# Forty attention stages and a few weight pieces at other places in the order of a fused attention block

### What is the reference?

```python
h = rmsnorm(x, norm_gain)
q_a, k_a, v_a, z_a, q_b, k_b, v_b, z_b, g_a, g_b = split(h @ w_in)       # D_MODEL 2048
att_a = chunked_relbias_attention(q_a, k_a, v_a, rel_bias_a)              # 16 heads of 64, 9 chunks of 64 keys
att_b = sliding_window_sink_gqa(q_b, k_b, v_b, t5_bias, sinks_b)          # 16 heads of 64, 2 kv heads, 2 chunks
u_a = (silu(z_a) * att_a) @ w_branch_a
u_b = (silu(z_b) * att_b) @ w_branch_b
mixed = sigmoid(g_a) * u_a + sigmoid(g_b) * u_b
return rmsnorm(x + mixed @ w_out, final_gain)
```

### What was edited?

STEPS gets another order around own groups 1, 11, 13 and 14, branch B's blocks 0 and 3 and branch A's block 1; two of branch A's late pieces change places (A_TICKS); about forty stages stand behind other pieces or quarters. Number, size and kind of pieces, stages and instructions stay. One wait is added ahead of the turn of branch B's values, as that turn now comes before the first group's. The diff, cut:

```diff
@@ -105,15 +105,16 @@
 EARLY_PIECES = 3
 MID = OWN_PIECES // 2
 STEPS = [
-    *kv_steps(0, 0, ("own", 1, 0, 4)), *kv_steps(0, 1, ("own", 1, 4, 8)), *kv_steps(1, 0, ("own", 2)),
+    *kv_steps(0, 0, ("own", 1, 0, 3)), *kv_steps(0, 1, ("own", 1, 3, 8)), *kv_steps(1, 0, ("own", 2)),
...
-    *kv_steps(6, 0, ("own", 9, 0, 4)), *kv_steps(6, 1, ("own", 9, 4, 8)), *kv_steps(7, 0, ("own", 10)),
-    *kv_steps(7, 1, ("bb", 0, 0, 4), ("own", 11, 0, 4)), *kv_steps(8, 0, ("own", 11, 4, 8), ("bb", 1, 0, 4)),
-    *kv_steps(8, 1, ("own", 12)), *kv_steps(9, 0, ("bb", 2, 0, 4), ("own", 13, 0, 4)),
-    *kv_steps(9, 1, ("own", 13, 4, 8), ("ba", 0, 0, 3)), *kv_steps(10, 0, ("bb", 3, 0, 4), ("own", 14, 0, 4)),
-    *kv_steps(10, 1, ("own", 14, 4, 8), ("ba", 1, 0, 3)), *kv_steps(11, 0, ("own", 15, 0, 5)),
+    *kv_steps(6, 0, ("own", 9, 0, 4)), *kv_steps(6, 1, ("own", 9, 4, 8)),
+    *kv_steps(7, 0, ("own", 10), ("bb", 0, 0, 2)), *kv_steps(7, 1, ("bb", 0, 2, 4), ("own", 11, 0, 3)),
+    *kv_steps(8, 0, ("own", 11, 3, 8), ("bb", 1, 0, 4)), *kv_steps(8, 1, ("own", 12)),
+    *kv_steps(9, 0, ("bb", 2, 0, 4), ("own", 13, 0, 4)), *kv_steps(9, 1, ("own", 13, 4, 8), ("ba", 0, 0, 3)),
+    *kv_steps(10, 0, ("bb", 3, 0, 3), ("own", 14, 0, 1), ("bb", 3, 3, 4), ("own", 14, 1, 7), ("ba", 1, 0, 1)),
+    *kv_steps(10, 1, ("own", 14, 7, 8), ("ba", 1, 1, 3)), *kv_steps(11, 0, ("own", 15, 0, 5)),
     *kv_steps(11, 1, ("own", 15, 5, 8))]
 AT_STEPS = len(HEAD)
 AT = {step: AT_STEPS + n for n, step in enumerate(STEPS)}
@@ -121,7 +122,7 @@
 assert len(AT) == len(STEPS) == 2 * len(TILES) + OWN_PIECES * (len(GROUPS) - 1) + 4 * BR_PIECES + EARLY_BLOCKS * EARLY_PIECES
 
 
-A_TICKS = [(2, 0), (2, 2), (2, 4), (3, 0), (0, 6), (1, 6), (3, 2), (3, 4), (2, 6), (3, 6)]
+A_TICKS = [(2, 0), (3, 0), (2, 2), (2, 4), (0, 6), (1, 6), (3, 2), (3, 4), (2, 6), (3, 6)]
 A_DONE = [A_TICKS.index((r, BKT - OWN_KT)) for r in range(OUT_BLOCKS)]
 BRANCH_TICKS = len(A_TICKS)
...
-    put(("kv", 0, 0), 0, ("own_out", 0), *[("v_first", t) for t in range(SPAN)])
-    put(("own", 1), 3, ("own_turn", 0))
-    put(("kv", 0, 1), 1, ("vb_turn",))
-    put(("kv", 0, 1), 2, ("kb_split",))
+    put(("kv", 0, 0), 0, *[("v_first", t) for t in range(SPAN)])
+    put(("kv", 0, 0), 1, ("own_out", 0))
+    put(("kv", 0, 0), 3, ("vb_turn",))
+    put(("own", 1), 1, ("kb_split",))
     put(("kv", 0, 1), 3, ("kv_out", 0))
+    put(("own", 1), 5, ("own_turn", 0))
     put(("own", 1), 7, ("k_split", 0))
...
     put(("own", 4), 0, ("gated_hi", A, 0), ("b_scores", 0), ("own_turn", 3))
     put(("own", 4), 2, ("b_exp", 0))
-    put(("own", 4), 3, ("values", A, 1))
-    put(("own", 4), 5, ("b_turn", 0), ("k_split", 2))
-    put(("kv", 3, 0), 0, ("values", B, 0), ("gated_lo", A, 0))
-    put(("kv", 3, 0), 1, ("a_scores", 2, 0))
+    put(("own", 4), 4, ("values", A, 1))
+    put(("own", 4), 5, ("b_turn", 0))
+    put(("own", 4), 6, ("k_split", 2))
+    put(("kv", 3, 0), 0, ("values", B, 0))
...
-    put(("kv", 10, 0), 0, ("ba_out", 0))
-    put(("bb", 3), 0, ("own_out", 13))
-    put(("own", 14), 5, ("bb_out", 3), ("kv_out", 10))
-    put(("own", 14), 6, ("gated_hi", A, 6))
-    put(("ba", 1), 2, ("k_split", 7))
+    put(("ba", 0), 2, ("ba_out", 0))
+    put(("bb", 3), 1, ("own_out", 13))
+    put(("bb", 3), 3, ("bb_out", 3))
+    put(("ba", 1), 0, ("kv_out", 10))
+    put(("kv", 10, 1), 2, ("gated_hi", A, 6))
+    put(("own", 14), 7, ("k_split", 7))
     put(("kv", 11, 0), 0, ("ba_out", 1))
-    put(("kv", 11, 0), 3, ("own_out", 14))
-    put(("own", 15), 2, ("a_scores", 7, 0), ("gated_lo", A, 6))
+    put(("kv", 11, 0), 3, ("gated_lo", A, 6))
+    put(("own", 15), 0, ("own_out", 14))
+    put(("own", 15), 2, ("a_scores", 7, 0))
     put(("own", 15), 3, ("a_exp", 7, 0))
-    put(("own", 15), 4, ("a_turn", 7, 0), ("a_scores", 7, 1))
-    put(("kv", 11, 1), 0, ("a_exp", 7, 1))
-    put(("kv", 11, 1), 2, ("a_turn", 7, 1))
+    put(("own", 15), 4, ("a_scores", 7, 1), ("a_turn", 7, 0), ("a_exp", 7, 1))
+    put(("kv", 11, 1), 1, ("a_turn", 7, 1))
     put(("kv", 11, 1), 3, ("kv_out", 11))
     put(("own", 15), 5, ("v_turn", 7))
-
-    branch = {0: [("own_out", 15), ("values", A, 7)], 1: [("gated_hi", A, 7), ("gated_lo", A, 7)], 4: [("u_out", 0)],
-              5: [("u_out", 1)], 6: [("mix_turn", 0)], 8: [("mix_turn", 1)]}
-    out = {3: [("u_out", 2)], 8: [("u_out", 3)], 12: [("mix_turn", 2)], 15: [("mix_turn", 3)]}
+    put(("own", 15), 7, ("values", A, 7))
+
+    branch = {1: [("gated_hi", A, 7), ("own_out", 15), ("gated_lo", A, 7)], 3: [("u_out", 0)],
+              5: [("mix_turn", 0), ("u_out", 1)], 8: [("mix_turn", 1)]}
+    out = {4: [("u_out", 2)], 9: [("u_out", 3)], 12: [("mix_turn", 2)], 15: [("mix_turn", 3)]}
     for r, done in enumerate(OUT_DONE):
         if r == OUT_PARTS - 1:
             out.setdefault(done, []).append(("y_base",))
...
@@ -976,6 +980,7 @@
                 elif name == "vb_turn":
                     wait_turn(s)
                     pe.wait_ge(kv_taken, 2)
+                    pe.wait_ge(v_first_ready, SPAN)
                     for j in range(2):
                         cols = slice(B_KEYS + WINDOWS[j].start, B_KEYS + WINDOWS[j].stop)
                         mm = nc.tensor.transpose(T[:, j * P:(j + 1) * P], kv_row[:, cols], ident[:, :])
```

More of the change, by code:

```diff
@@ L216, in stage_table @@
     head[HEAD.index(("kvb", 3))] = [("kv_b_out",)]
-    put(("kv", 0, 0), 0, ("own_out", 0), *[("v_first", t) for t in range(SPAN)])
-    put(("own", 1), 3, ("own_turn", 0))
-    put(("kv", 0, 1), 1, ("vb_turn",))
-    put(("kv", 0, 1), 2, ("kb_split",))
+    put(("kv", 0, 0), 0, *[("v_first", t) for t in range(SPAN)])
+    put(("kv", 0, 0), 1, ("own_out", 0))
+    put(("kv", 0, 0), 3, ("vb_turn",))
+    put(("own", 1), 1, ("kb_split",))
     put(("kv", 0, 1), 3, ("kv_out", 0))
+    put(("own", 1), 5, ("own_turn", 0))
     put(("own", 1), 7, ("k_split", 0))
     put(("kv", 1, 0), 0, ("own_out", 1))
-    put(("own", 2), 2, ("own_turn", 1), ("a_scores", 0, 0))
-    put(("own", 2), 3, ("a_exp", 0, 0))
+    put(("kv", 1, 0), 2, ("a_scores", 0, 0))
+    put(("own", 2), 2, ("own_turn", 1))
+    put(("own", 2), 4, ("a_exp", 0, 0))
     put(("own", 2), 7, ("a_scores", 0, 1))
[L228 to L231, removed]
+    put(("kv", 1, 1), 1, ("a_turn", 0, 0))
+    put(("kv", 1, 1), 2, ("own_out", 2))
+    put(("kv", 1, 1), 3, ("a_exp", 0, 1), ("kv_out", 1))
     put(("own", 3), 0, ("k_split", 1))
@@ L235, in stage_table @@
     put(("own", 3), 3, ("a_exp", 1, 0))
-    put(("kv", 2, 0), 0, ("values", A, 0))
-    put(("kv", 2, 0), 1, ("a_turn", 1, 0), ("a_scores", 1, 1))
+    put(("kv", 2, 0), 1, ("values", A, 0), ("a_turn", 1, 0))
     put(("kv", 2, 0), 3, ("own_turn", 2))
-    put(("kv", 2, 1), 0, ("a_exp", 1, 1))
-    put(("kv", 2, 1), 1, ("own_out", 3))
+    put(("own", 3), 4, ("a_scores", 1, 1))
+    put(("kv", 2, 1), 1, ("a_exp", 1, 1), ("own_out", 3))
     put(("kv", 2, 1), 2, ("a_turn", 1, 1))
@@ L244, in stage_table @@
     put(("own", 4), 2, ("b_exp", 0))
-    put(("own", 4), 3, ("values", A, 1))
-    put(("own", 4), 5, ("b_turn", 0), ("k_split", 2))
-    put(("kv", 3, 0), 0, ("values", B, 0), ("gated_lo", A, 0))
-    put(("kv", 3, 0), 1, ("a_scores", 2, 0))
+    put(("own", 4), 4, ("values", A, 1))
+    put(("own", 4), 5, ("b_turn", 0))
+    put(("own", 4), 6, ("k_split", 2))
+    put(("kv", 3, 0), 0, ("values", B, 0))
+    put(("kv", 3, 0), 1, ("a_scores", 2, 0), ("gated_lo", A, 0))
     put(("kv", 3, 0), 2, ("a_exp", 2, 0), ("own_out", 4))
@@ L250, in stage_table @@
     put(("kv", 3, 0), 3, ("values", B, 1))
[L251 to L254, removed]
+    put(("own", 5), 0, ("a_turn", 2, 0), ("gated_hi", A, 1))
+    put(("own", 5), 1, ("a_scores", 2, 1), ("gated_lo", A, 1))
+    put(("own", 5), 3, ("own_turn", 4))
+    put(("kv", 3, 1), 1, ("a_exp", 2, 1))
     put(("kv", 3, 1), 3, ("a_turn", 2, 1))
@@ L256, in stage_table @@
     put(("own", 5), 4, ("kv_out", 3))
[L257 to L265, removed]
@@ L266, in stage_table @@
-    put(("own", 7), 1, ("values", A, 3))
+    put(("own", 5), 5, ("values", A, 2))
+    put(("own", 5), 6, ("gated_hi", B, 0))
+    put(("own", 5), 7, ("gated_hi", A, 2), ("k_split", 3))
+    put(("kv", 4, 0), 1, ("gated_lo", B, 0), ("own_out", 5))
+    put(("kv", 4, 0), 2, ("gated_lo", A, 2))
+    put(("kv", 4, 0), 3, ("a_scores", 3, 0))
+    put(("own", 6), 1, ("own_turn", 5))
+    put(("own", 6), 4, ("a_exp", 3, 0))
+    put(("own", 6), 7, ("a_turn", 3, 0))
+    put(("kv", 4, 1), 0, ("a_scores", 3, 1))
@@ L267, in stage_table @@
+    put(("kv", 4, 1), 1, ("a_exp", 3, 1))
+    put(("kv", 4, 1), 2, ("kv_out", 4), ("own_out", 6))
+    put(("own", 7), 0, ("a_turn", 3, 1))
     put(("own", 7), 2, ("k_split", 4))
+    put(("kv", 5, 0), 3, ("values", A, 3))
     put(("own", 7), 4, ("gated_hi", A, 3))
-    put(("own", 7), 5, ("own_turn", 6), ("a_scores", 4, 0))
+    put(("own", 7), 5, ("a_scores", 4, 0), ("own_turn", 6))
     put(("own", 7), 7, ("own_out", 7))
+    put(("kv", 5, 1), 0, ("kv_out", 5))
```

(40 more changed lines are left out.)

### What does the profiler show before the change?

The page is one execution under the profiler, slowest core; times in us unless marked ns, Lnnn a source line. Parts: engine busy times, 40 slices in busy tenths (PEclk is TensorE's granted clock), DMA queues, the critical chain, the costliest instruction groups (busy, mean ns, idle before and its releaser), DMA issues.

```text
span 565.5 us, 8006 instructions; the slowest of 8 cores (561.3 to 565.5 us)
## 1 busy us (share of the span) xinstructions
PE 551.2 (97%) x3089; PEld 493.1 (87%) x3089; DVE 426.6 (75%) x510; ACT 358.3 (63%) x479; POOL 37.5 (7%) x25
## 2 busy tenths in 40 slices
PE   7999999999999999999999999999999999999994
PEld 7888889999998899899899988998889888978884
DVE  3988567777867978776786796568777767699994
ACT  4765534676757766766665766458645656577784
POOL 0646400000000000000000000000000000000021
PEclk8999999999999999999999999999999999999998
DMA  7996454569567565886565597888788997999932
GB/s 218 329 327 210 152 177 162 203 226 291 186 216 228 188 212 191 255 276 203 183 210 187 192 301 246 301 272 269 240 276 263 277 323 224 306 332 339 325 147 76
DMA packets 38790, 134.83 MB, mean 238 GB/s; under 512 B 4576, under 2 KB 5216, under 8 KB 38624
## 3 DMA queue, kind: packets, MB, share of 16 engines
q1 hardware_dynamic: 37024, 128.54, 69.9%
q10 hardware_dynamic: 1728, 5.78, 3.0%
HBM read 133.25 MB, written 1.05 MB: 237 GB/s over the span
## 4 chain that ended last, share of the span: by engine, by line
PE 90%; DVE 5%; ACT 2%; DMA 1%; issue 1%; ACTq 0%; DVEq 0%
PE ps L910 30%; PE ps L833 18%; PE ps L834 17%; PE ps L835 17%; DVE w_lo L706 3%; PE ps L1022 2%; PE ps L1001 2%; PE ps L1047 2%; DMA gain_sb<-gain_in 1%; ACT w_hi L701 1%; PE ps L974 1%; PE ps L1015 1%; ACT probs L1255 0%; PE ps L987 0%; PE ps L1055 0%
## 5 line engine op out<-in xcount | busy, mean ns | idle before, releaser
L706 DVE TENSOR_TENSOR w_lo<-raw,w_hi 128x1024 fp32r<-128x1024 f32 (+1 forms) x228 | 278.7, 1247 | 66.6 <-ACT w_hi L701 61.8
L701 ACT ACTIVATE w_hi<-raw 128x1024 fp32r<-128x1024 f32 (+1 forms) x228 | 237.4, 1055 | 105.8 <-PE ps L835 53.1
L833 PE MATMUL ps<-w_hi,x_hi 128*128 128x512 f32 (+1 forms) x341 | 134.7, 395 | 3.0 <-DVE w_lo L693 2.3
L834 PE MATMUL ps<-w_lo,x_hi 128*128 128x512 f32 (+1 forms) x341 | 132.7, 389 | 0.0
L835 PE MATMUL ps<-w_hi,x_lo 128*128 128x512 f32 (+1 forms) x341 | 132.6, 389 | 0.0
L910 PE MATMUL ps<-x_hi,w_hi 128*128 128x320 f32 x384 | 88.3, 311 | 0.0
L910 PE MATMUL ps<-x_lo,w_hi 128*128 128x320 f32 x384 | 87.5, 309 | 0.0
L910 PE MATMUL ps<-x_hi,w_lo 128*128 128x320 f32 x384 | 87.5, 309 | 0.0
L833 PEld LDWEIGHTS ps<-w_hi,x_hi 128*128 128x128 f32 x341 | 64.8, 190 | 15.5 <-DVE x_lo L1601 2.5
L835 PEld LDWEIGHTS ps<-w_hi,x_lo 128*128 128x128 f32 x341 | 64.8, 190 | 13.4
L834 PEld LDWEIGHTS ps<-w_lo,x_hi 128*128 128x128 f32 x341 | 65.0, 190 | 11.2
(11 more groups left out here) (147 smaller groups left out, 578.4 us busy)
## 6 DMA issues: line engine op xcount, KB each, us to landing
raw<-weights_in SPq DMA_DIRECT2D x227, 512.0 KB, 6.2
x_land<-x_t_in SPq DMA_DIRECT2D x15, 320.0 KB, 13.6
bias_a<-place_a_in ACTq DMA_DIRECT2D x7, 640.0 KB, 7.1
residual<-x_own_in SPq DMA_DIRECT2D x1, 1024.0 KB, 9.9
z_t<-final_gain_in SPq DMA_DIRECT2D x3, 256.0 KB, 6.7
bias_a<-place_a_in SPq DMA_DIRECT2D x1, 640.0 KB, 7.1
bias_b<-place_b_in SPq DMA_DIRECT2D x1, 512.0 KB, 8.0
bias_b<-place_b_in ACTq DMA_DIRECT2D x1, 512.0 KB, 5.8
```

Of the source, the lines that this page charges most:

```text
L701: nc.scalar.activation(w_hi[:, g % SPLIT, part], raw_piece(g)[:, part], ACT.Copy).then_inc(hi_ready, 1)
L706: nc.vector.tensor_tensor(lo_piece(g)[:, part], raw_piece(g)[:, part], w_hi[:, g % SPLIT, part].bitcast(F32), ALU.subtract).then_inc(lo_re ...
L833: nc.tensor.matmul(out_ap, s_hi, m_hi, start=first, stop=False, skip_group_check=shared)
L834: nc.tensor.matmul(out_ap, s_hi, m_lo, start=False, stop=False, skip_group_check=shared)
```

### How long did it take before?

| | before |
|---|---|
| time, median of 3 runs | 567.59 us (567.38 to 568.28) |
| profiled execution, its time / span of its slowest core | 567.36 / 565.5 us |
| spans of the 8 cores | 561.3 to 565.5 us |
| TensorE busy | 551.2 us, 3089 products |
| VectorE busy | 426.6 us, 510 instructions |
| ScalarE busy | 358.3 us, 479 instructions |
| TensorE busy in 0 to 20 us | 16.60 us |
| TensorE's longest waits in the middle | 0.6 to 0.7 us each |
| DMA | 134.83 MB, mean 238 GB/s |

### Did it help?

The edit hardly moved the run time (-0.3%).

| | before | after |
|---|---|---|
| time, median of 7 runs each | 567.64 us | 565.98 us |
| ratio to before, with its 95% interval | | 0.997 (0.9959 to 0.998) |
| span of the slowest core in the profiled execution | 565.5 us | 564.7 us |
| TensorE / VectorE / ScalarE busy | 551.2 / 426.6 / 358.3 us | 551.7 / 426.9 / 357.9 us |

The account below looks back on a forecast made before the run. TensorE was taken to bound the kernel, busy 551.2 of 565.5 us. Minus 0.7, 0.6 and 0.5, plus 0.3 to 0.7 us, gave about minus 1.2 us: 566.4 us, between 565.0 and 568.2 us.

Parts of the forecast that it names:

- only its idle time of about 2.8 us in the middle: Four short mid-kernel stalls, the part of TensorE's 14.3 us idle time that a new order can give back.
- The 8.6 us of idle time counted for the last 16 us: TensorE's idle time at the kernel's end, where final sums and normalisation run one after the other; not touched.
- The stall of 0.7 us behind the first branch-B softmax: In 180 to 190 us: values of pair 1 go later, the split comes about 1.5 us earlier; minus 0.7 us.
- The wait of 0.6 us at the turn of head 7,0: Turn waiting for probabilities: 0.58 us of scores of 7,1 go ahead, one VectorE split leaves; minus 0.6 us.
- The branch stages give 0.5 us, less 0.1 to 0.3 us for a new wait: 1.1 us stall in 500 to 510: values 7 leave, mixing turn 0 follows its block by one piece.
- The fourth stall, 0.35 us at the values of pair 6: Last of the four mid-kernel TensorE stalls, 0.35 us, expected to stay.
- The turn of branch B's values at the start: Needs all five early value tiles 5.3 us into the first key tile of 7.04 us; the splits should fit.
- 0.3 to 0.7 us of small new waits in the other moved stages: Cost added for new small waits in forty moved stages: plus 0.3 to 0.7 us.
- The strongest way to the slower side: VectorE late at branch stages and early tile read-out; three 1 us stalls give 569.5 us; slower by over 0.2%: 0.15.

### Why was the prediction right, and which of its terms were mis-sized?

The forecast was 566.4 us, about 1.2 us less than before, from short waits of TensorE in a kernel whose products do not change. Measured: 565.98 us, 1.66 us less. The main cause is the order of the last attention and branch stages: it takes away TensorE's wait of 0.6 us on the probabilities of the last pair and its wait of 0.7 us on the low half of a mixing turn. With only the part of the change from the first half of the last value tile on, the kernel took 566.08 us beside 567.28 us, ratio 0.9979 (0.9967 to 0.9991), and TensorE's path from the first key piece to the last product fell by 1.49 of the 1.58 us that the whole change takes off; with everything but that part it took 567.34 us, ratio 0.9998 (0.9987 to 1.0009).

Point by point:

- **TensorE bounds the kernel, and only its idle time of about 2.8 us in the middle can be had: right in kind.** TensorE's busy time is 551.2 us before and 551.7 us after, and the stretch with the output products stayed at 46.1 us. The 8.6 us of idle time counted for the last 16 us are 8.1 us, as that window ends 0.5 us behind the span; the 2.8 us hold, since they are the sum of the four stalls. They are no upper bound, though: at own group 15 a recorded 0.62 us was worth 0.87 us.
- **The stall of 0.7 us behind the first branch-B softmax goes when the values of pair 1 stand one piece later: wrong, the step that failed.** From the second half of tile 2 to tile 3, where it lies, TensorE took 23.60 instead of 23.84 us on the slowest cores, and from tile 2 to tile 3 it gained 0.35 us in all. VectorE stands still for 1.2 us for the softmax and then has 1.2 us of multiplication and 1.5 us of values work. Moving the values behind two splits frees the first waiting piece, but the third split, that of the next key piece, then comes after them, and TensorE waits 0.5 us for it. The time that VectorE owes stays; what is won is only the slack of the pieces that pass before it is paid.
- **The wait of 0.6 us at the turn of head 7,0 goes because the scores of head 7,1 stand ahead of it: right, and larger than said.** The stretch from the first to the second half of tile 11 (own group 15) fell from 16.41 to 15.54 us. With that exchange as the only edit it was 15.74 to 15.75 us on the two cores with a full clock, so the exchange is worth 0.66 us, with 0.08 given back in the next stretch. What left VectorE's path besides was not a split but a subtraction that held it for 0.20 us; the probabilities are done 0.20 us sooner without it. Here the wait did not move on. The piece behind it is a long one, 7 us of products of a value tile, and in before and with the exchange alone VectorE stands idle for 3.0 us of it, so it catches up there.
- **The branch stages give 0.5 us, less 0.1 to 0.3 us for a new wait: mechanism half named, and larger net.** The stretch from the second half of tile 11 to the output products fell from 29.54 to 28.94 us. The prediction gave this to values 7 leaving the stretch and counted the earlier mixing turn as a cost. Values 7 alone give 0.2 us. The earlier read-out and mixing turn alone give 0.4 us, since the low half of turn 0, which turn 1 waits for, now goes ahead of the read-out of block 1. The cost that was named is real by itself: with the earlier turn alone its wait on the gate grew from 0.38 to 0.60 us. With the earlier values beside it, it is 0.28 us, less than before.
- **The fourth stall, 0.35 us at the values of pair 6, stays: right.** It is 0.35 us in both kernels.
- **The turn of branch B's values at the start waits for nothing: right, with its place misread.** It stands behind the last quarter of the first key piece, 7.0 us in and not 5.3, so there is more room than was counted. TensorE has no recorded idle time there. The stretch from the first key piece to tile 2 grew by 0.07 us.
- **0.3 to 0.7 us of small new waits in the other moved stages: a little less, and not recorded as waits.** The stretches up to tile 2 and from tile 3 to tile 11 grew by 0.07 + 0.19 = 0.26 us, which uses up most of the 0.35 us between them. Behind the first product of tile 3, TensorE's recorded idle time up to tile 11 is 0.36 us before and after, and it is nothing in the first stretch, so which moved stages cost the 0.26 us stays open.
- **The strongest way to the slower side, VectorE late for splits behind read-outs placed early: did not come.** VectorE is idle for 6.0 us at the read-out that now stands ahead of the second half of tile 10, but two pieces behind that half are split by then: from the first half of tile 10 to that of tile 11 TensorE takes 34.52 us, before and after.

That the sum came out close is in part luck: too much was expected of the first stall and too little of the two late ones, and these errors took each other off.

### What carries over to other kernels?

Where one engine is saturated, list its waits one by one and ask of each what independent work of that engine stands right behind it: exchanging the two took 0.66 us off here and cost 0.08 us in the next stretch. Moving a helper engine's work to a later place helped here only as far as slack lay behind it: a wait of 0.71 us by one piece became one of 0.51 us by another. In a chain of turns with one shared buffer, put the low half that frees the buffer ahead of the next block's read-out (0.4 us here). Compare stretches between the same products on all cores, not spans: here they repeat within about 0.1 us and make a gain of 0.2 us readable.

### What did the runs show of the hardware that was not expected?

- A wait costs TensorE more than its records show. At own group 15 the records show 0.62 us of idle time before and none after, and the stretch got 0.87 us shorter. A product of 512 columns is shown with 0.39 us but the next one starts 0.22 to 0.24 us later, so up to some 0.17 us of each gap hides under the last record: the waiting turn began 1.01 us after the product ahead of it, where the scores that now stand there begin 0.23 us after it, 0.78 us sooner. The Trainium skill (Perfetto Trace Analysis, Identifying the Most-Contended Engine) says that matmul busy time is no good measure of the distance to the peak, because products are pipelined. The trace agrees: in the 15.54 us of that stretch products are shown busy for all of it and weight loads for 14.24 us.
- A wait can shrink or vanish where TensorE's granted clock is lower. With the old late order the wait on the probabilities is 0.6 us on every core with a clock of 1.00 in its stretch. In one execution with other clocks there it was still 0.6 us on four cores at 0.92 to 0.93, but 0.2 us on one at 0.94 and not recorded on one at 0.88; so a wait that is missing at another clock does not show that an edit removed it. A lower clock in one stretch left no lead in the next: behind a stretch at 0.85 to 0.89 VectorE's instructions began, counted from the next one's start, within 0.03 us of where they begin behind one at 1.00.
- The start differs by about 3 us between cores of one execution (first product of a weight piece at 7.0 to 10.1 us), and by 4.1 us at the first key piece (84.52 to 88.63 us), more than twice what the change is worth; from there on all cores run alike.
